# Suffix sums of stick-breaking attention from softplus terms split in two float32r parts

## The diff under test

Three buffers are added in the memory that the banded attention's operands used: `nl_hi` and `nl_lo` (float32r) and the two constant triangles as float32r. ACT copies `nl` rounded into `nl_hi` in two halves (blocks 0 and 1, 896 columns; blocks 2 and 3, 384 columns), DVE subtracts to get `nl_lo`, and PE sums both parts in float32r. There is one `nl_hi` and one `nl_lo` for all heads, so each head waits until the sums of the head before are done. The second half of a head is made in front of the first logits of the next head; for head 7 in front of its sums.

```diff
+TRI_HALVES = (slice(0, TRI_AT[2]), slice(TRI_AT[2], N_TRI))
...
+def stick_tensors(K, c):
+
+    K.b2["nl_hi"], K.b2["nl_lo"] = (K.tensor("b2_nl_" + part, [P, N_TRI], F32R, c) for part in ("hi", "lo"))
+    K.b2["triangles"] = K.tensor("b2_triangles", [P, 2, P], F32R, c)
...
     def sums(n):
-        nl = B["tri"][n % 2][0]
         for i in range(NT):
             width = T - i * P
             bank = K.take(("ssum", n, i))
             pe.wait_ge(*K.vacant(("ssum", n, i)))
+            pe.wait_ge(*K.at("triangles", "made"))
+            for half in range(i // 2, 2):
+                pe.wait_ge(*K.at("stick_low", (n, half)))
             for j in range(i, NT):
-                pe.wait_ge(*K.emptied(("slog", n, j)))
-                pe.wait_ge(*K.at("stick_masked", (n, j)))
-            for j in range(i, NT):
-                m = mm(bank[:, (j - i) * P:width], K.m_gt if j == i else K.ones, nl[:, TRI_AT[j]:TRI_AT[j] + T - j * P],
-                       start=j == i, stop=j == NT - 1)
+                for part in (B["nl_hi"], B["nl_lo"]):
+                    m = mm(bank[:, (j - i) * P:width], B["triangles"][:, int(j > i), :],
+                           part[:, TRI_AT[j]:TRI_AT[j] + T - j * P], start=j == i and part is B["nl_hi"],
+                           stop=j == NT - 1 and part is B["nl_lo"])
             m.then_inc(*K.fill(("ssum", n, i)))
             K.give(("ssum", n, i))
...
# DVE
+    def remainders(n, half):
+        part = TRI_HALVES[half]
+        if n:
+            ve.wait_ge(*K.filled(("ssum", n - 1, NT - 1)))
+        ve.wait_ge(*K.at("stick_high", (n, half)))
+        tt(B["nl_lo"][:, part], B["tri"][n % 2][0][:, part], B["nl_hi"][:, part], SUB).then_inc(
+            *K.inc("stick_low", (n, half)))
+
     def logs(n, blocks):
         nl, lb = B["tri"][n % 2]
         for i in blocks:
+            if i == 3:
+                remainders(n, 0)
+            if i == 0 and n:
+                remainders(n - 1, 1)
...
     def sums(n):
         lb = B["tri"][n % 2][1]
+        if n == 7:
+            remainders(7, 1)
...
# ACT
+    def rounded(n, half):
+        part = TRI_HALVES[half]
+        if n:
+            ac.wait_ge(*K.filled(("ssum", n - 1, NT - 1)))
+        elif half == 0:
+            ac.wait_ge(*window_read(K, 7))
+            act(B["triangles"][:, 0, :], K.m_gt, ACT.Copy)
+            act(B["triangles"][:, 1, :], K.ones, ACT.Copy).then_inc(*K.inc("triangles", "made"))
+        for i in (2 * half, 2 * half + 1):
+            ac.wait_ge(*K.emptied(("slog", n, i)))
+            ac.wait_ge(*K.at("stick_masked", (n, i)))
+        act(B["nl_hi"][:, part], B["tri"][n % 2][0][:, part], ACT.Copy).then_inc(*K.inc("stick_high", (n, half)))
+
     def logs(n, blocks):
         lb = B["tri"][n % 2][1]
         for i in blocks:
+            if i == 3:
+                rounded(n, 0)
+            if i == 0 and n:
+                rounded(n - 1, 1)
...
     def sums(n):
         lb = B["tri"][n % 2][1]
+        if n == 7:
+            rounded(7, 1)
```

More of the change, by code:

```diff
@@ L2184, in b2_tensors, with window_tensors, s @@
     B["v"] = [s(f"v{i}", [P, NT, 256]) for i in range(2)]
+    B["tri"] = [(s(f"nl{i}", [P, N_TRI]), s(f"lb{i}", [P, N_TRI])) for i in range(2)]
+def window_tensors(K, c):
+    def s(name, shape):
+        return K.tensor("b2_" + name, shape, F32, c)
+    B = K.b2
     for n, shape in (("q_w", [P, 4, T]), ("k_w", [P, 2, T]), ("v_w", [P, NT, P]), ("bias", [P, 8, 256]), ("sink", [P, 8]),
@@ L2187, in b2_tensors @@
         B[n] = s(n, shape)
-    B["tri"] = [(s(f"nl{i}", [P, N_TRI]), s(f"lb{i}", [P, N_TRI])) for i in range(2)]
     K.bias_dram = K.nc.dram_tensor("bias_rows", (8, 384), F32, kind="Internal").ap()
+def stick_tensors(K, c):
+    K.b2["nl_hi"], K.b2["nl_lo"] = (K.tensor("b2_nl_" + part, [P, N_TRI], F32R, c) for part in ("hi", "lo"))
+    K.b2["triangles"] = K.tensor("b2_triangles", [P, 2, P], F32R, c)
 def b2_out_tensors(K, c):
@@ L3666, in build @@
             b2_tensors(K, c)
+            with ExitStack() as windows:
+                window_tensors(K, windows)
+            stick_tensors(K, c)
         with ExitStack() as c:
```

## What the kernel has to compute

```
z = einsum(q, k) * scale                        # logits, per block of 128 queries
causal = kpos < qpos
log_beta = log_sigmoid(z)
log_1mb  = where(causal, log_sigmoid(-z), 0)
suffix   = cumsum(log_1mb, reverse=True) - log_1mb     # over keys
a = where(causal, exp(log_beta + suffix), 0)
o = a @ v
```

## The kernel as it stood

| What | Value |
| --- | --- |
| time, median of 3 runs | 3828.09 us (3822.56 to 3829.18) |
| the profiled execution | 3824.22 us, span 3822.9 us |
| busy share of PE, DVE, ACT, POOL | 91%, 61%, 40%, 13% |
| busy in 2060 to 2072: PE, DVE, ACT, POOL | 10.96, 8.81, 8.56, 4.06 of 12.00 us |
| busy in 2072 to 2084: PE, DVE, ACT, POOL | 11.09, 8.90, 7.12, 3.99 of 12.00 us |
| idle of DVE before L2513, for PE L2384, 1990 to 2110 | 12.2 us, 7 times |
| idle of ACT before L301, for DVE L2513, 1990 to 2110 | 27.8 us, 11 times |

### Profiler output for the unedited kernel

The page is one execution under the profiler, slowest core; times in us unless marked ns, Lnnn a source line. Parts: engine busy times, 40 slices in busy tenths (PEclk is TensorE's granted clock), DMA queues, the critical chain, the costliest instruction groups (busy, mean ns, idle before and its releaser), DMA issues.

```text
span 3822.9 us, 40474 instructions
## 1 busy us (share of the span) xinstructions
PE 3483.6 (91%) x16578; PEld 2860.3 (75%) x16578; DVE 2324.1 (61%) x3077; ACT 1529.6 (40%) x2073; POOL 491.2 (13%) x203
## 2 busy tenths in 40 slices
PE   6888899997899987999999999999789888899998
PEld 5777678875777776888786777888577777677886
DVE  5777755557677776775675236654549776524334
ACT  5666432224666653222345233222442354423222
POOL 0000000000221210000223330000234111230000
PEclk9999999997999998999999999999899998999999
DMA  3111122222223322333210224332223101322221
GB/s 132 51 54 51 56 77 100 90 89 75 96 80 100 99 83 88 123 131 110 84 47 32 89 88 160 132 121 88 72 77 127 55 22 40 121 88 88 100 91 63
DMA packets 58104, 331.86 MB, mean 87 GB/s; under 512 B 5840, under 2 KB 8064, under 8 KB 23104
## 3 DMA queue, kind: packets, MB, share of 16 engines
q1 hardware_dynamic: 57920, 329.28, 24.1%
HBM read 320.72 MB, written 8.53 MB: 86 GB/s over the span
## 4 chain that ended last, share of the span: by engine, by line
PE 70%; DVE 17%; ACT 10%; issue 2%; DVEq 0%; DMA 0%; POOL 0%; POOLq 0%; SPq 0%; ACTq 0%
PE banks L555 10%; PE banks L556 10%; PE banks L557 10%; PE banks L576 10%; PE banks L578 10%; PE banks L577 10%; DVE c_acc L3190 5%; ACT m_EW L301 2%; ACT w_hi L301 2%; ACT work L301 2%; DVE w_lo L534 1%; ACT L296 1%; DVE work L669 1%; PE banks L907 1%; DVE work L758 1%
## 5 line engine op out<-in xcount | busy, mean ns | idle before, releaser
L576 PE MATMUL banks<-u_hi,w_hi 128*128 128x512 f32 x1664 | 658.8, 396 | 42.9 <-DVE u_lo L617 27.6
L301 ACT ACTIVATE w_hi<-stage 128x2048 fp32r<-128x2048 f32 (+4 forms) x268 | 486.5, 1817 | 484.5 <-PE banks L557 392.4
L577 PE MATMUL banks<-u_lo,w_hi 128*128 128x512 f32 x1664 | 655.0, 394 | 0.0
L578 PE MATMUL banks<-u_hi,w_lo 128*128 128x512 f32 x1664 | 654.2, 393 | 0.0
L534 DVE TENSOR_TENSOR w_lo<-stage,w_hi 128x2048 fp32r<-128x2048 f32 (+1 forms) x183 | 419.4, 2293 | 208.9 <-ACT w_hi L301 208.1
L534 POOL TENSOR_TENSOR w_lo<-stage,w_hi 128x2048 fp32r<-128x2048 f32 (+1 forms) x85 | 344.1, 4050 | 1552.0 <-ACT w_hi L301 1552.0
L555 PE MATMUL banks<-u_hi,w_hi 128*128 128x512 f32 (+1 forms) x1224 | 494.7, 404 | 17.2 <-DVE u_lo L617 11.9
L556 PE MATMUL banks<-u_lo,w_hi 128*128 128x512 f32 (+1 forms) x1224 | 482.5, 394 | 0.0
L557 PE MATMUL banks<-u_hi,w_lo 128*128 128x512 f32 (+1 forms) x1224 | 481.9, 394 | 0.0
L576 PEld LDWEIGHTS banks<-u_hi,w_hi 128*128 128x128 f32 x1664 | 317.0, 191 | 118.7 <-issue 52.8
L578 PEld LDWEIGHTS banks<-u_hi,w_lo 128*128 128x128 f32 x1664 | 316.8, 190 | 67.5
(11 more groups left out here) (392 smaller groups left out, 5751.7 us busy)
## 6 DMA issues: line engine op xcount, KB each, us to landing
stage<-weights SPq DMA_DIRECT2D x244, 1024.0 KB, 4.8
m_decayed<-running_sums SPq DMA_DIRECT2D x32, 512.0 KB, 5.4
ff_mod_w<-mod_weights SPq DMA_DIRECT2D x13, 1024.0 KB, 6.9
ffn_mod_w<-mod_weights SPq DMA_DIRECT2D x11, 1024.0 KB, 6.9
gates<-work SPq DMA_DIRECT2D x8, 512.0 KB, 4.5
stage<-weights SPq DMA_DIRECT2D x4, 768.0 KB, 4.2
stage<-weights SPq DMA_DIRECT2D x8, 384.0 KB, 3.2
stage<-weights SPq DMA_DIRECT2D x9, 256.0 KB, 3.1
```

Of the source, the lines that this page charges most:

```text
L301: return self.e.activation(out, in_, func, **more)
L576: pe.e.matmul(dst[j], hi, X.hi[:, k, :], start=k == 0, stop=False)
L577: pe.e.matmul(dst[j], hi, X.lo[:, k, :], start=False, stop=False)
L578: m = pe.e.matmul(dst[j], lo, X.hi[:, k, :], start=False, stop=k == w.kt - 1)
```

## Measured

The edit hardly moved the run time (+0.23%).

The changed kernel took 3836.04 us (median of 13 runs, 3830.47 to 3838.87), the kernel before 3827.18 us (13 runs): a ratio of 1.0023, 95% interval 1.0016 to 1.003, so 8.9 us slower. The profiled execution took 3836.76 us, with a span of 3835.4 us.

The account below looks back on a forecast made before the run. PE was taken as the limit while projections are interleaved, the chain through ACT and DVE in the last heads. 7.3 us lost against 3 gained gave plus 4 to 5 us: 3832 us expected, range 3823 to 3843.

Parts of the forecast that it names:

- The late heads: ACT queue, heads 4 to 6: second rounding awaits the last mask; next logits start 2.3 us later (heads 5, 6), 1.4 (head 4).
- The sums on PE: Suffix sums in float32r: 2.3 us per head instead of 4.3; 3 us gained in all, after head 0's 0.7 us later start.
- The last head: End of the stage: the last sums start 2.5 us later, of which their shorter time gives 1.2 us back.
- The clock: Strongest way to a slower end: longer PE gaps lower its clock at the stage's end, early heads gain nothing; 3844 us.

## Afterwards

### Why the prediction was right, and where its terms were not

The forecast was a small loss: 3832 us, range 3823 to 3843, from 7.3 us lost in the late heads and 3 us gained in the early ones. The kernel took 3836.04 us against 3827.18 us, 8.9 us more. The direction and the mechanism of the loss were right; the gain was not there, and the loss of the kernel came out about twice the forecast one. That the time lies inside the range is owed to the range's width.

The main cause: in ACT's queue the rounding of a head's last 384 columns stands in front of the next head's first logits, and it waits for the last diagonal mask, which POOL makes only after DVE has finished the head's last block. In the changed kernel ACT idled 10.3 us in all in front of six of the eight roundings, up to 1.8 us each. With everything kept but that wait taken away (the rounding read columns masked long before) the kernel took 3827.11 us, ratio 1.0006 (0.9997 to 1.0015) instead of 1.0023, and the stage of the stick-breaking heads took 116.73 us, as before the change (116.72), instead of 125.13. PE's wait for the parts is not the cause: with the added work but the old sums, which don't need the parts, the kernel took 3834.26 us (ratio 1.0026).

- The late heads. Forecast: ACT starts a head's first logits 2.3 us later in heads 5 and 6, 1.4 in head 4. Measured: the first subtractions of successive heads moved apart by 2.10 and 1.95 us for heads 5 and 6 and 1.19 for head 4. The added work with the old sums gave the same distances (12.32 and 12.50 us instead of 10.46 and 10.39), the new sums without the added work in these heads 10.46 and 10.39. The step was right, 0.8 us too large in all.
- The sums on PE. Forecast: 2.3 us instead of 4.3 per head, worth 3 us in heads 0, 1 and 3 after a start of head 0 that is 0.7 us late. This term failed. At the full clock the sums took 2.71 us, but those of head 0 started 2.5 us later after the first logits (11.78 instead of 9.32 us) because rounding, subtraction, mask, rounding and subtraction follow one another there with nothing to hide them, and PE, idle meanwhile, made them at the lower clock: 4.46 us. With the wait for the last mask taken away they started 1.2 us later, so half of this is the main cause again. From the first logits to the first subtraction of head 3 the changed kernel needs 68.92 us, the kernel before 69.00: a gain of 0.1 us instead of 3. The stretches to heads 2 and 3 did become 0.7 and 1.0 us shorter, and those to heads 0 and 1 together 1.55 longer. The split sums with the parts made for head 0 alone gave a ratio of 0.9997 (0.9989 to 1.0006).
- The last head. Forecast: sums 2.5 us late, 1.2 given back by their shorter time. Measured: 2.07 us late, and nothing given back; at the lower clock these sums took 5.35 us where the kernel before needs 4.57. With the values behind them, 0.4 us slower, the end of the stage came 3.25 us later instead of 1.3.
- The clock. The way to a slower end, 3844 us, was that longer gaps on PE lower its clock at the stage's end and the early heads gain nothing. Both came about, and the time lies between that and the forecast. The clock did fall: the granted clock was 0.75 to 0.79 between 2060 and 2104 us, where the kernel before had 1.00. But that is not the cause of the longer late heads: with filler matmuls in PE's gaps the clock from 2084 to 2104 us was 1.00 and the distances of heads 5 and 6 stayed at 12.33 us (12.56 and 12.34 in the changed kernel). The lower clock took the gain from the first and the last sums, and 1.5 us came back behind the stage, where the kernel before starts the next projection at the lower clock and the changed one doesn't.

One bound was not foreseen: with the rounding put one block later, behind the next head's first logits, the kernel took 3844.47 us (ratio 1.0048). The wait for the mask left the path, but a loop through PE's queue (sums, rest of the logits, values, next logits) and then ACT and DVE took 13.6 us per head.

Not settled: the stage accounts for 6.9 us of the measured 8.9 in the two traces; the rest is within the interval of the measurement.

### What to carry to other kernels

An added instruction costs what it makes the next instruction of its queue wait, not what it takes: here 0.52 us of rounding cost 1.0 us in a late head when the second half was made alone (11.48 us per head instead of 10.46), because its last input came from the other end of the head's chain, and 2 us when the first half's subtraction made that input later still. Before placing such work, look for the moment at which its last operand is ready and for who stands behind it in the queue; moving it later is no remedy if another engine's queue then waits for its result. And a shorter matmul is worth nothing where PE waits for other engines: sums of 2.7 instead of 4.3 us left the distance of the last heads at 10.46 and 10.39 us, while they gave 0.7 to 1.0 us in a head where PE was the limit.

### What the runs showed of the hardware that was not expected

A subtraction on DVE with both operands in SBUF ended only 0.4 us after the instruction that POOL was running. Timeline of DVE, then of POOL, of the changed kernel, head 1:

```profile
2018.75 4.56 DVE L2515 TENSOR_TENSOR b_nl_lo<-b_nl,b_nl_hi 128x384 fp32r<-128x384 f32 x1 [1.64 <-ACT b_nl_hi L301]
...
2018.39 4.51 POOL L534 TENSOR_TENSOR w_lo<-stage,w_hi 128x2048 fp32r<-128x2048 f32 x1 [0.74 <-ACT w_hi L301]
```

Alone the same subtraction takes 0.56 us (2091.72 in the same trace). The other way round, a mask on POOL that met a 1.08 us subtraction on DVE took 1.24 us instead of 0.46 (at 2015.33). The Trainium skill's page "SBUF — State Buffer", section "SBUF: two separate sides", says that DVE and POOL share a pair of ports which one of them holds for a whole instruction, also when a DVE operation has two SBUF inputs and POOL reads SBUF; both rows agree with it. Here the 4 us were hidden: the subtraction ended at 2023.31, and the sums that need it started at 2028.50, after a projection on PE. In the late heads the slow masks didn't count either: the one from 2088.75 on took 1.23 us, but the last mask had to wait for DVE until 2090.52 in any case.

The float32r sums of 20 matmuls took 2.71 us at the full clock, 0.4 more than their 5120 columns at the pace of 512-column matmuls (0.23 us each, where the forecast had 2.3 us): a matmul of 128 columns, 0.06 us at that pace, is followed by the next after 0.06 to 0.12 us.
